# Differential attention and neighbourhood attention: RMS norm off ScalarE, four tiles finished together, scores issued two tiles ahead, transposes inside the loop

## What was changed

In the differential attention the RMS norm leaves ScalarE: the squares and their sum go to VectorE, and the mean and the power -0.5 to GpSimd. Each of the three accumulator banks is released and copied by itself. VectorE works on the four query tiles of a block with one instruction on 512 columns where it had four on 128. TensorE issues the scores of tile i+2 ahead of the V products of tile i (before: i+1), and transposes a block after tile 12 of the next one (before: tile 3). In the neighbourhood attention the scores of tile n+2 come ahead of the V products of tile n (before: behind them), four tiles share one bank and are divided and gated together, the exponentials have three buffers where they had two, and the transposes, their copies and their stores run inside the loop, one group for every four tiles of each second head from the third head on; four groups stay behind the loop. The bias table of the next head is exponentiated after tile 8 (before: tile 3).

```diff
--- before.py
+++ after.py
@@ -381,10 +381,11 @@
     t.p = plan_prep(c, A, True)
     A.off = m1
     t.Pt = [A.alloc([128, 1024], BF16) for _ in range(NPT)]
-    t.Osb = A.alloc([128, 3, 512], F32)
+    t.Oflat = A.alloc([128, 8 * 129], F32)
+    t.Osb = t.Oflat.rearrange("p (a d) -> p a d", d=129)
     t.rr = [A.alloc([128, 16], F32) for _ in range(2)]
     t.ob = [A.alloc([128, 4, 128], F32) for _ in range(2)]
-    t.junk = A.alloc([128, 128], F32)
+    t.tb = A.alloc([128, 4, 128], F32)
     t.yb = [A.alloc([128, 512], BF16) for _ in range(2)]
     A.off = m
     t.SP = [c.psall[:, 0:1024], c.psall[:, 1024:2048]]
@@ -483,55 +484,49 @@
     n.then_inc(*up("dytr", l, blk))
 
 
+KT_TRANSPOSE = 12
+
+
 def pe_diff_attn(e, c, l):
     t, up, at = c.diff, c.up, c.at
     gate(e, c, "dprep", l)
     pe_diff_scores(e, c, l, 0)
+    pe_diff_scores(e, c, l, 1)
     for i, (h, qb, kt) in enumerate(DIFF_ITERS):
         blk = i // NT
-        if i + 1 < len(DIFF_ITERS):
-            pe_diff_scores(e, c, l, i + 1)
+        if i + 2 < len(DIFF_ITERS):
+            pe_diff_scores(e, c, l, i + 2)
         e.wait_ge(*at("dexp", l, i))
-        if kt == 0 and blk >= 1:
-            e.wait_ge(*at("dOcp", l, blk - 1))
         pt = t.Pt[i % NPT]
-        for cc in range(2):
-            for j in range(4):
-                bk, off = acc_slice(cc * 4 + j)
-                n = e.matmul(t.Ob[bk][:, off:off + 129], pt[:, cc * 512 + j * 128:cc * 512 + (j + 1) * 128], t.V[:, kt, h, :],
-                             start=(kt == 0 and off == 0), stop=(kt == NT - 1), skip_group_check=True)
-        n.then_inc(*up("dPV", l, i))
-        if kt == 3 and blk >= 1:
+        for a in range(8):
+            bk, off = acc_slice(a)
+            if kt == 0 and blk >= 1 and off == 0:
+                e.wait_ge(*at("dOcp", l, blk - 1, bk))
+            n = e.matmul(t.Ob[bk][:, off:off + 129], pt[:, a * 128:(a + 1) * 128], t.V[:, kt, h, :],
+                         start=(kt == 0 and off == 0), stop=(kt == NT - 1), skip_group_check=True)
+            if kt == NT - 1 and (off == 258 or a == 7):
+                n.then_inc(*up("dO", l, blk, bk))
+            elif a == 7:
+                n.then_inc(*up("dPV", l, i))
+        if kt == KT_TRANSPOSE and blk >= 1:
             pe_diff_transposes(e, c, l, blk - 1)
     pe_diff_transposes(e, c, l, NT - 1)
     e.drain().then_inc(*up("end_pe", "dattn", l))
 
 
-def act_diff_norm(e, c, l, blk):
-    t, up, at = c.diff, c.up, c.at
-    rr, ob = t.rr[blk % 2], t.ob[blk % 2]
-    e.wait_ge(*at("dob", l, blk))
-    for j in range(4):
-        e.activation(out=t.junk, in_=ob[:, j, :], func=AF.Square, accum_out=rr[:, 4 * j + 3:4 * j + 4]).then_inc(*up("dsq", l, blk, j))
-        e.wait_ge(*at("dsq", l, blk, j))
-    r3 = rr.rearrange("p (j k) -> p j k", k=4)[:, :, 3]
-    e.activation(out=r3, in_=r3, func=AF.Ln, scale=1.0 / 128, bias=c.epsc).then_inc(*up("dsq", l, blk, "ln"))
-    e.wait_ge(*at("dsq", l, blk, "ln"))
-    e.activation(out=r3, in_=r3, func=AF.Exp, scale=-0.5).then_inc(*up("drs", l, blk))
+def at_diff_pv(c, l, i):
+
+    return c.at("dPV", l, i) if i % NT < NT - 1 else c.at("dO", l, i // NT, 2)
 
 
 def act_diff_attn(e, c, l):
     t, up, at = c.diff, c.up, c.at
     gate(e, c, "dprep", l)
     for i, (h, qb, kt) in enumerate(DIFF_ITERS):
-        blk = i // NT
         e.wait_ge(*at("dS", l, i))
         if i >= NPT:
-            e.wait_ge(*at("dPV", l, i - NPT))
+            e.wait_ge(*at_diff_pv(c, l, i - NPT))
         e.activation(out=t.Pt[i % NPT], in_=t.SP[i % 2], func=AF.Exp).then_inc(*up("dexp", l, i))
-        if kt == 1 and blk >= 1:
-            act_diff_norm(e, c, l, blk - 1)
-    act_diff_norm(e, c, l, NT - 1)
     e.drain().then_inc(*up("end_act", "dattn", l))
 
 
@@ -541,29 +536,38 @@
     for blk in range(NT):
         h, qb = blk // 4, blk % 4
         b = blk % 2
-        rr, ob, yb = t.rr[b], t.ob[b], t.yb[b]
-        e.wait_ge(*at("dPV", l, blk * NT + NT - 1))
-        for k3 in range(3):
-            n = e.tensor_copy(out=t.Osb[:, k3, 0:387], in_=t.Ob[k3][:, 0:387])
-        n.then_inc(*up("dOcp", l, blk))
-        e.wait_ge(*at("dOcp", l, blk))
-        for j in range(4):
-            (b0, f0), (b1, f1) = acc_slice(j), acc_slice(4 + j)
-            O0, O1 = t.Osb[:, b0, f0:f0 + 129], t.Osb[:, b1, f1:f1 + 129]
-            e.reciprocal(out=rr[:, 4 * j:4 * j + 1], in_=O0[:, 128:129])
-            e.reciprocal(out=rr[:, 4 * j + 1:4 * j + 2], in_=O1[:, 128:129]).then_inc(*up("dch", l, blk, j, 0))
-            e.wait_ge(*at("dch", l, blk, j, 0))
-            e.tensor_tensor(out=rr[:, 4 * j + 2:4 * j + 3], in0=rr[:, 4 * j + 1:4 * j + 2], in1=t.neglam, op=ALU.mult)
-            e.tensor_scalar(out=ob[:, j, :], in0=O0[:, 0:128], scalar1=rr[:, 4 * j:4 * j + 1], scalar2=None, op0=ALU.mult).then_inc(*up("dch", l, blk, j, 1))
-            e.wait_ge(*at("dch", l, blk, j, 1))
-            n = e.scalar_tensor_tensor(out=ob[:, j, :], in0=O1[:, 0:128], scalar=rr[:, 4 * j + 2:4 * j + 3], in1=ob[:, j, :], op0=ALU.mult, op1=ALU.add)
-        n.then_inc(*up("dob", l, blk))
+        rr, ob, tb, yb = t.rr[b], t.ob[b], t.tb, t.yb[b]
+        O = t.Osb
+        for bk in range(3):
+            w = 258 if bk == 2 else 387
+            e.wait_ge(*at("dO", l, blk, bk))
+            if blk >= 1:
+                e.wait_ge(*at("dch", l, blk - 1, 2))
+            e.tensor_copy(out=t.Oflat[:, bk * 387:bk * 387 + w], in_=t.Ob[bk][:, 0:w]).then_inc(*up("dOcp", l, blk, bk))
+        e.wait_ge(*at("dOcp", l, blk, 2))
+        if blk >= 2:
+            e.wait_ge(*at("dyb", l, blk - 2))
+            e.wait_ge(*at("drs", l, blk - 2))
+        e.reciprocal(out=rr[:, 0:8], in_=O[:, :, 128]).then_inc(*up("dch", l, blk, 0))
+        e.wait_ge(*at("dch", l, blk, 0))
+        e.tensor_scalar(out=rr[:, 4:8], in0=rr[:, 4:8], scalar1=t.neglam, scalar2=None, op0=ALU.mult).then_inc(*up("dch", l, blk, 1))
+        e.tensor_tensor(out=ob, in0=O[:, 0:4, 0:128], in1=bc(rr[:, 0:4].unsqueeze(2), [128, 4, 128]), op=ALU.mult)
+        e.wait_ge(*at("dch", l, blk, 1))
+        e.tensor_tensor(out=tb, in0=O[:, 4:8, 0:128], in1=bc(rr[:, 4:8].unsqueeze(2), [128, 4, 128]), op=ALU.mult).then_inc(*up("dch", l, blk, 2))
+        e.wait_ge(*at("dch", l, blk, 2))
+        e.tensor_tensor(out=ob, in0=ob, in1=tb, op=ALU.add).then_inc(*up("dch", l, blk, 3))
+        e.wait_ge(*at("dch", l, blk, 3))
+        e.tensor_tensor(out=tb, in0=ob, in1=ob, op=ALU.mult).then_inc(*up("dch", l, blk, 4))
+        e.wait_ge(*at("dch", l, blk, 4))
+        e.tensor_reduce(out=rr[:, 8:12], in_=tb, axis=AX.X, op=ALU.add).then_inc(*up("dob", l, blk))
+        e.tensor_tensor(out=ob, in0=ob, in1=bc(t.swb.unsqueeze(1), [128, 4, 128]), op=ALU.mult).then_inc(*up("dch", l, blk, 6))
+        e.wait_ge(*at("dch", l, blk, 6))
+        e.tensor_tensor(out=ob, in0=ob, in1=t.G[:, qb * 4:qb * 4 + 4, h * 128:(h + 1) * 128], op=ALU.mult).then_inc(*up("dch", l, blk, 7))
+        e.wait_ge(*at("dch", l, blk, 7))
         e.wait_ge(*at("drs", l, blk))
-        for j in range(4):
-            e.scalar_tensor_tensor(out=ob[:, j, :], in0=ob[:, j, :], scalar=rr[:, 4 * j + 3:4 * j + 4], in1=t.swb, op0=ALU.mult, op1=ALU.mult).then_inc(*up("dch", l, blk, j, 2))
-            e.wait_ge(*at("dch", l, blk, j, 2))
-            n = e.tensor_tensor(out=yb[:, j * 128:(j + 1) * 128], in0=ob[:, j, :], in1=t.G[:, qb * 4 + j, h * 128:(h + 1) * 128], op=ALU.mult)
-        n.then_inc(*up("dyb", l, blk))
+        if blk >= 2:
+            e.wait_ge(*at("dytr", l, blk - 2))
+        e.tensor_tensor(out=yb.rearrange("p (j d) -> p j d", d=128), in0=ob, in1=bc(rr[:, 12:16].unsqueeze(2), [128, 4, 128]), op=ALU.mult).then_inc(*up("dyb", l, blk))
         e.wait_ge(*at("dytr", l, blk))
         if blk >= 2:
             e.wait_ge(*at("yst%d" % b, "d", l, blk - 2))
@@ -581,9 +585,18 @@
 
 
 def pool_diff_attn(e, c, l):
+    t, up, at = c.diff, c.up, c.at
     gate(e, c, "dprep", l)
     for j in range(4):
         load_w(e, c, "W%d" % j, c.Wq[j], l, C_NA + j * 512, 512, "n", l)
+    for blk in range(NT):
+        rr = t.rr[blk % 2]
+        e.wait_ge(*at("dob", l, blk))
+        e.tensor_scalar(out=rr[:, 8:12], in0=rr[:, 8:12], scalar1=1.0 / 128, scalar2=EPS, op0=ALU.mult, op1=ALU.add).then_inc(*up("dms", l, blk))
+        e.wait_ge(*at("dms", l, blk))
+        if blk >= 2:
+            e.wait_ge(*at("dyb", l, blk - 2))
+        e.tensor_tensor(out=rr[:, 12:16], in0=rr[:, 8:12], in1=c.mhalf[:, 0:4], op=ALU.pow).then_inc(*up("drs", l, blk))
     e.drain().then_inc(*c.up("end_pool", "dattn", l))
 
...
@@ -712,6 +726,24 @@
     m.then_inc(*up("nS", l, n))
 
 
+def na_block_at(n):
+
+
+    hh, i = NA_ITERS[n]
+    return (hh // 2 - 1) * 4 + i // 4 if hh >= 2 and hh % 2 == 0 and i % 4 == 3 else None
+
+
+def pe_na_transposes(e, c, l, blk):
+    t, up, at = c.na, c.up, c.at
+    j4, qb = blk // 4, blk % 4
+    e.wait_ge(*at("nY", l, (2 * j4 + 1) * 4 + qb))
+    if blk >= 1:
+        e.wait_ge(*at("nycp", l, blk - 1))
```

(144 more changed lines are left out.)

## The computation

```python
def _diff_branch(u, qk_norm_w, lam, subln_w, lam_init, cos, sin):
    ...
    def one_block(qblk):
        s = jnp.einsum('bhcqd,bhckd->bhcqk', qblk, k).astype(jnp.float32)
        p = jax.nn.softmax(s, axis=-1)
        attn = p[:, :, 0] - lam_full * p[:, :, 1]
        return jnp.einsum('bhqk,bhkd->bhqd', attn.astype(v.dtype), v)
    ...
    o = _rmsnorm(o, subln_w) * (1.0 - lam_init)
    return o.reshape(b, L, DIFF_WIDTH) * jax.nn.silu(g)

def _na_branch(u, qk_norm_w, rpb):
    ...
    s = jnp.einsum('bhrqd,bhrjkd->bhrqjk', qg, kb).astype(jnp.float32)
    ...
    s = jnp.where(col_ok[:, None, :], s + bias[None], -jnp.inf)
    p = jax.nn.softmax(s.reshape(s.shape[:4] + (kh * GRID_W,)), axis=-1).reshape(s.shape)
    o = jnp.einsum('bhrqjk,bhrjkd->bhrqd', p.astype(vb.dtype), vb)
    ...
    return o * jax.nn.silu(g)
```

## Where the time went without the edit

| what | value |
|---|---|
| time, median of 3 | 3920.52 us (3917.26 to 4024.4) |
| the profiled execution's own time | 3918.33 us |
| its span (slowest core) | 3916.8 us |
| busy: PE, DVE, ACT, POOL | 61%, 43%, 49%, 24% |
| exponentials of the differential attention (L531), both layers | 512, 510.4 us |
| exponentials of the neighbourhood attention (L756), both layers | 256, 171.4 us |
| TensorE, one pair of score products (L472) in the differential attention, at 411.84 us | 0.39 us |
| granted clock, differential attention of layer 0, slices of 50 us from 250 to 650 us | 0.74 to 0.87 |
| granted clock, neighbourhood attention of layer 0, slices from 850 to 1050 us | 0.50 |
| VectorE finishing one neighbourhood tile: reciprocal (L789) and gating (L791), mean of one | 0.160 and 0.284 us |

### Profiler output for the unedited kernel

The page is one execution under the profiler, slowest core; times in us unless marked ns, Lnnn a source line. Parts: engine busy times, 40 slices in busy tenths (PEclk is TensorE's granted clock), DMA queues, the critical chain, the costliest instruction groups (busy, mean ns, idle before and its releaser), DMA issues.

```text
span 3916.8 us, 56123 instructions; the slowest of 8 cores (3886.7 to 3916.8 us)
## 1 busy us (share of the span) xinstructions
PE 2391.1 (61%) x16848; PEld 1300.6 (33%) x16848; DVE 1697.0 (43%) x3363; ACT 1902.0 (49%) x2701; POOL 942.7 (24%) x721
## 2 busy tenths in 40 slices
PE   1976666956484438343667866669655754483439
PEld 1434333434351214121223434334343521141214
DVE  2742322556315653663126532224564156626631
ACT  4356665444333764573123566664443237635730
POOL 0730000510005542552005400004100054416520
PEclk9988787955576669666888987879655766695669
DMA  6030000041113441455323200000311123323455
GB/s 137 14 45 7 7 5 7 1 100 46 49 20 81 109 96 25 110 118 134 119 70 57 45 5 6 6 5 3 86 57 41 27 73 113 96 25 105 123 141 185
DMA packets 185127, 244.98 MB, mean 63 GB/s; under 512 B 70268, under 2 KB 150140, under 8 KB 182792
## 3 DMA queue, kind: packets, MB, share of 16 engines
q1 hardware_dynamic: 132776, 205.60, 18.1%
q0 software_dynamic: 52064, 35.79, 6.9%
HBM read 226.27 MB, written 50.86 MB: 71 GB/s over the span
## 4 chain that ended last, share of the span: by engine, by line
PE 39%; ACT 22%; issue 16%; DVE 14%; DMA 5%; POOL 2%; POOLq 1%; DVEq 1%; ACTq 1%; SPq 0%
PE psall L270 10%; PE psall L1515 6%; ACT arena L531 5%; PE psall L501 5%; PE psall L1021 4%; DVE arena L1371 4%; ACT arena L1305 3%; PE psall L472 3%; PE psall L1039 2%; ACT arena L756 2%; ACT L1328 2%; ACT L1317 2%; POOL arena L1180 1%; ACT arena L515 1%; PE psall L711 1%
## 5 line engine op out<-in xcount | busy, mean ns | idle before, releaser
L531 ACT ACTIVATE arena<-psall 128x1024 bf16<-128x1024 f32 x512 | 510.4, 1023 | 120.9 <-PE psall L472 117.1
L501 PE MATMUL psall<-arena 128*128 128x129 bf16 x4096 | 369.2, 242 | 287.9 <-ACT arena L531 239.0
L270 PE MATMUL psall<-arena 128*128 128x512 bf16 x2048 | 462.7, 385 | 35.1 <-POOLq L1563 24.1
L501 PEld LDWEIGHTS psall<-arena 128*128 128x128 bf16 x4096 | 279.1, 108 | 443.4 <-issue 443.4
L1249 PE MATMUL psall<-arena 128*128 128x128 bf16 x64 | 17.0, 265 | 450.1 <-ACT arena L1317 436.9
L270 PEld LDWEIGHTS psall<-arena 128*128 128x128 bf16 x2048 | 200.3, 99 | 273.7 <-issue 52.1
L1515 PE MATMUL psall<-arena 128*128 128x512 bf16 x1024 | 254.6, 415 | 52.8 <-DMA arena<-yT 52.8
L756 ACT ACTIVATE arena<-psall 128x640 f32<-128x640 f32 (+1 forms) x256 | 171.4, 676 | 214.9 <-PE psall L711 149.9
L130 POOL DMA_DIRECT2D arena<-w_in x46 | 41.0, 897 | 971.1 <-ACTq L767 505.4
L781 DVE TENSOR_TENSOR arena<-arena 128x640 bf16<-128x640 f32 (+1 forms) x256 | 202.6, 792 | 142.5 <-ACT arena L756 119.9
L547 DVE COPY arena<-psall 128x387 f32<-128x387 f32 x96 | 47.9, 554 | 457.9 <-PE psall L501 457.9
(11 more groups left out here) (154 smaller groups left out, 4489.1 us busy)
## 6 DMA issues: line engine op xcount, KB each, us to landing
arena<-csT_d SPq DMA_DIRECT2D x64, 1024.0 KB, 6.9
arena<-x SPq DMA_DIRECT2D x48, 512.0 KB, 6.0
arena<-na_tab SPq DMA_DIRECT2D x16, 1344.0 KB, 6.0
arena<-w_in POOLq DMA_DIRECT2D x20, 1024.0 KB, 21.4
yT<-arena SPq DMA_DIRECT2D x128, 128.0 KB, 1.9
arena<-yT SPq DMA_DIRECT2D x8, 2048.0 KB, 12.8
arena<-w_out POOLq DMA_DIRECT2D x8, 1024.0 KB, 24.4
sf_d<-arena SPq DMA_DIRECT2D x64, 128.0 KB, 1.7
```

The costliest lines, as they stand in the source:

```text
L270: i = e.matmul(c.ps[use % 7], c.hdnT[:, k, tok], c.Wq[j][:, k, :], start=(k == 0), stop=(k == 7))
L501: n = e.matmul(t.Ob[bk][:, off:off + 129], pt[:, cc * 512 + j * 128:cc * 512 + (j + 1) * 128], t.V[:, kt, h, :], start=(kt == 0 and off == ...
L531: e.activation(out=t.Pt[i % NPT], in_=t.SP[i % 2], func=AF.Exp).then_inc(*up("dexp", l, i))
```

## On the chip

The edit saved 12.5% of the run time.

The changed kernel takes 3432.39 us (median of 4, lowest 3428.7) against 3921.07 us: ratio 0.8749, 95% interval 0.8724 to 0.8775, so 489 us less.

The account below looks back on a forecast made before the run. ScalarE was taken to bound the differential loop, nearly balanced engines the whole; 2 x (153 + 80) = 466 us off 3920.5 gave 3455, with stalls 3475 us, range 3395 to 3590.

Parts of the forecast that it names:

- the two stages that were named: Each layer's differential attention loop and neighbourhood attention, said to lose 153 and 80 us a layer.
- the sum: Both attention stages over two layers: 2 x (153 + 80) = 466 us off 3920.5, giving 3455 us.
- The 20 us added for stalls: Whole kernel: stalls on hand-overs between three nearly balanced engines raise 3455 us to 3475.
- The differential loop goes from 444 to 291 us, 153 less a layer.: Differential attention, 16 blocks of 16 tiles: a block falls from 27.7 to 18.2 us.
- the edge: Passage between differential blocks: TensorE's waits of 1.43 and 5.34 us shrink to about 1 us, plus 1 at low clock.
- the pace of a tile: Differential loop: with the norm off ScalarE and banks freed singly, 1.13 us a tile becomes 0.98 to 1.05.
- After such pauses the granted clock is 1.2 GHz and not 2.4.: Differential block edge: after TensorE waits 1.43 and 5.34 us, eight V products take 1.02 us instead of 0.62.
- VectorE's new work is 9 to 11 us a block, inside twelve tiles.: Differential loop: eight VectorE operations on 512 columns take 9 to 11 us, done before the block's transposes.
- The strongest way to a slower kernel: Differential loop: VectorE and GpSimd chain exceeds twelve tiles, transposes stop TensorE; 31 us a block, 4026 us; slower 0.02.
- 62 in the loop: Neighbourhood attention loop: 1.70 us a tile becomes 1.22, 218 us becomes 156, 62 less a layer.
- VectorE's work falls to 1.1 us a tile: Neighbourhood loop: finishing four tiles at once leaves VectorE about 1.1 us of work a tile.
- 18 in the transposes: Neighbourhood attention: twelve of sixteen final transposes move into the loop, 18 us less a layer.

## Afterwards

### Why the time fell by 489 us, and where the prediction was right and wrong

**The cause of the outcome.** Two things of similar size. First, the RMS norm of each differential block left ScalarE: with it put back where it was, after tile 1 of the next block, the changed kernel takes 3652.5 us, 220 of the 489. These 220 us have three parts. 90 are ScalarE's wait in the norm for VectorE's block result (gone when the same norm comes after tile 8, 3562.2 us). 77 are the lump: cut in five pieces the same instructions give 3485.7 us, with no waits of the squares for each other and no pause of 2.45 us in TensorE, after most of which its clock falls from 2.4 to 1.2 GHz; no run parts these two. 53 are the work itself. Second, TensorE issues score products before it stops at V products whose input is not ready: with one tile of lead in place of two in the differential loop the kernel takes 3559.0 us (127 more, of which 102 are the stage, 313 against 262 us a layer at the full clock; the other 25 are not explained), with the scores behind the V products in the neighbourhood loop 3521.8 us (89 more).

By stages, for one layer: of the 178 us of the differential attention 107.5 are the norm, 51 the order of the scores and 19.5 are left; of the 65.5 us of the neighbourhood attention 43 are the order, 20 lie behind the loop (26 us before, 5.6 after, as twelve of sixteen groups of transposes at 1.48 us each are now inside it), and about 3 are left. Each part was undone alone, and that they add is assumed. What is left was not tried one by one: the release bank by bank, the joint finish of four tiles, the third buffer of the exponentials, the later transposes of the differential blocks.

**"Forecast 3475 us, 446 less."** Measured 3432.4, 489 less, inside the range; the two stages that were named hold the gain. For two layers the sum was 50 us too low in the differential attention and 29 us too high in the neighbourhood attention; that these partly cancel is luck. The 20 us added for stalls were not needed.

**"The differential loop goes from 444 to 291 us, 153 less a layer."** Right in the edge, wrong in what sets the pace. That the edge of the block, the norm and the low clock after it cost most is what the runs show (107.5 us a layer with the norm put back). But the forecast took the pace of a tile to fall with the norm and the bank release, and gave the order of the scores no price. With both of these in place and the scores one tile ahead, two tiles still take 2.26 us, 1.13 each, as before; the second tile of lead makes it 0.92, 51 us of the 178. The size was too small: 440 to 262, 178 less. The pace was put at 0.98 to 1.05 us a tile and is 0.92 (fourteen exponentials in 13.02 us; 0.98 had been read from a pair of 1.96 us, which holds the full length of the last one). The Trainium skill (ScalarE: Activation LUTs, What ACT_TABLE_LOAD costs) gives 186 ns + 0.833 ns an element less 93 ns of overlap for activations in a row, 0.946 us for 1024 as an estimate from it; the trace is 2 to 3% under it. The edge was put at 1 us and another for the clock; ScalarE waits 0.54 us and the granted clock is 1.00 from 250 to 475 us. A block is 15.4 us, not 18.2. What was left out is the end of the stage: TensorE waits 9.0 us for the last block's result before the final transposes, with nothing left to hide it.

**"After such pauses the granted clock is 1.2 GHz and not 2.4."** Right, though not after every pause. Before, it was 0.74 to 0.87 of full over the stage; after, 1.00, with TensorE busy 24 of 25 us. With the norm in one lump after tile 8 a pause of 2.45 us is followed by four tiles at 1.52 us on core 4, and of 170 such pauses 139 were followed by the low clock. The Trainium skill (TensorE: Matmul & The Clock Gate, Part 1) says that the gate has these two levels and goes by how busy the engine has been; the traces agree: 1.00 in the full loop, 0.50 in the neighbourhood attention with TensorE busy 78% of the loop (134 of 172 us).

**"VectorE's new work is 9 to 11 us a block, inside twelve tiles."** Right, a little shorter: from the first copy at 392.51 us to the end of the last product at 401.35 us it is 8.8 us, the wait for GpSimd included, and TensorE never waits for the transposes' input in the loop. The strongest way to a slower kernel did not come.

**"The neighbourhood attention loses 80 us a layer: 62 in the loop, because VectorE's work falls to 1.1 us a tile, 18 in the transposes."** The transposes are nearly right (20 us: 26 us behind the loop before, 5.6 after). The loop lost 46 us (218 to 172): it takes 1.34 us a tile and not 1.22. The reason given was wrong. With the short VectorE work kept and only the old order of the scores put back, the loop takes 215 us, 3 less than before; with the new order 172. In the kernel before, the next scores stood in TensorE's queue behind V products that wait for VectorE's product, so ScalarE waited for them (61.4 of the 78.5 us of idle time before its exponentials of five key blocks, from 820 to 1030 us), and VectorE for ScalarE: no engine was full (PE 131.6, DVE 146.2, ACT 101.8 of 218 us). The failed step is to price a loop by its busiest engine when the rows show all of them waiting. The other term that the sum lacked is the exponential of the next head's bias table: seven times in the loop it makes the step from one tile to the next 3.37 us where it is 1.23 otherwise, 15 us or 0.12 a tile, which is the distance from 1.22 to 1.34. Why the other tiles take 1.23 us, with VectorE busy 123 of the 172 us, 0.96 a tile, stays open: it and ScalarE still wait for each other and for scores, and no run tried it.

### What to carry to other kernels

Before pricing an engine's work, look at where it stands in the queue of an engine that cannot pass it: small work that waits on another engine between the instructions of a tight loop cost four times what it costs when it is ready and scattered (220 us against 53 for the same instructions on ScalarE). On TensorE put every product whose inputs are ready ahead of one that must wait; this gave about as much (127 and 89 us) as taking the norm off ScalarE. A pause of TensorE can cost twice, once as pause (2.45 us here) and once in the tiles at half clock behind it (four at 1.52 us in place of 0.92). Rare long instructions in a tight loop belong in the sum as well: seven of 2.44 us cost 15 us a layer here.

### What the runs showed of the hardware

- A square and the read of its sum between two exponentials cost 0.27 us for 128 columns, little more than half of the 0.49 us at which such squares follow each other when each waits for the one before.
- With the norm in one lump after tile 8, TensorE pauses 2.45 us at the full clock; of 170 such pauses in one and the same execution 139 were followed by score pairs at 1.2 GHz and 31 were not. The stage spread from 322 to 332 us between cores, and by 1.4 us with the norm in five pieces, where the pause is not there.
- GpSimd's power of 4 elements a row took 1.40 us, that of 16 elements in the projections 3.09. In the differential loop VectorE waits 1.04 us for the former, TensorE and ScalarE do not.
